# Factor rows written to DRAM and read back in lines, and adaptation tiles multiplied two at a visit

## The chip, the cores and the metric

The kernel runs on one core of a Trainium2 chip. The metric is device time in microseconds (us) for one execution; the median of three runs counts. TensorE (PE) multiplies matrices, VectorE (DVE), ScalarE (ACT) and GpSimd (POOL) work on vectors, SyncE (SP) issues most of the DMA transfers. PSUM is the memory into which TensorE writes, here eight banks of 128 x 512 fp32.

## The reference

Two transformer blocks are chained, each with a depth of 2, on 256 tokens of width 1024, all in fp32. The first block is a stack of feed-forward, mixer, feed-forward. The second block is modulated by a conditioning vector `c` (for the tokens) and `c_ctx` (for 256 tokens of context):

```python
def ada_chunks(cvec, w, b):
    m = jax.nn.silu(cvec) @ w + b          # w: 1024 x 6144, for each layer
    return jnp.split(m[..., None, :], 6, axis=-1)

def second_block(x, c, ctx, c_ctx, w_ada, b_ada, norm_g, ...):
    h, hc = x, ctx                          # x: the first block's output, after rms_norm(x, final_norm)
    for layer in range(DEPTH):
        with_ctx = layer < DEPTH - 1
        sh_m, sc_m, gt_m, sh_f, sc_f, gt_f = ada_chunks(c, w_ada[layer], b_ada[layer])
        csh_m, csc_m, cgt_m, csh_f, csc_f, cgt_f = ada_chunks(c_ctx, w_ada[layer], b_ada[layer])
        ...                                 # even layer: gMLP and neighbourhood attention; odd: attention
        h = h + gt_m * rms_norm_2(y, g_post_m)
        f = conv_ffn(modulate(h, g_pre_f, sh_f, sc_f), w_up[layer], conv_w[layer], conv_b[layer], w_down[layer])
        h = h + gt_f * rms_norm_2(f, g_post_f)
        if with_ctx:                        # the same for hc, with cgt_m and cgt_f
            ...
    return h
```

A factor row is such a vector of 1024 values that multiplies every token: `gt_m * g_post_m` and `gt_f * g_post_f` for the tokens and the context, and `final_norm`, which closes the first block.

## The kernel before

All of the kernel is one program, written by hand for each engine; the order of the instructions on each engine is fixed, and semaphores tie the engines together. Weights come as tiles of 1 MB (128 x 2048 fp32) by SyncE into three slots; ScalarE rounds each to a high part (L1267), VectorE makes the low part (L1929), and TensorE multiplies with both (`mm`, L549 and L550). The same is done to activations, so an fp32 product costs TensorE three passes of fewer bits.

In order of time: layer 0 and layer 1 of the first block, each feed-forward (`ffn1`), mixer, feed-forward (`ffn2`); then the second block's layer 0 (`even`, with the context) and its convolutional feed-forward (`conv_ffn`), then layer 1 (`odd`) and its convolutional feed-forward. A feed-forward of the first block (`ffn`, L836) runs over j = 0 to 10: TensorE multiplies a tile of "gate" and one of "up" into two pairs of banks each out of three pairs; VectorE sums their parts (L2028), ScalarE takes silu (L1381), VectorE multiplies; then the "down" product runs over n = 0 to 10 (`down_tokens`).

**The adaptation.** `w_ada` is 48 tiles of 1 MB. Twelve are summed on GpSimd and only finished by TensorE (`row_sums`, L673). The other 36 are "fills" (L656): TensorE multiplies one with narrow stationary operands of 32 columns, in four strips of the array that share a bank, 16 records in the profile. Fills stand between the products of the first block, at the steps j that `ADA_AT` (L69) names in the four feed-forwards, and at five places in each mixer. Row sums stand where `SUMS_AT` says, in the third feed-forward behind j = 4. A tile of `w_ada` has one of two buffers. ScalarE's `fill` (L1282), at the same j, waits until TensorE has done fill f and then issues the load of tile f + 2 on its own DMA queue (L1288).

When the last fill of a layer is in, VectorE makes the columns of `mod` from the sums (`modulation`): the vector that scales a channel then stands across 128 partitions, 8 columns for 1024 channels. A factor that multiplies token by token is wanted as a row instead, the same in all 128 partitions. For that there is `gains`, for six keys: "final", m00 and m01 (mixer of layer 0, tokens and context), f00 and f01 (feed-forward of layer 0, the same), m10 (mixer of layer 1). For each half of a row VectorE writes a diagonal of the columns (`gain_diagonals`, L2377), TensorE multiplies it with a constant full of 1/256 (L729, one fp32 product that shows as two records of 512 columns) into a bank, and ScalarE copies it out times 256 (L1598):

```python
            def gains(key, banks):
                for h, b in enumerate(banks):
                    claim(b)
                    pe.wait_ge(*gain_diag[key, h])
                    mm(ps[b][:, :], const("mean256"), gain_diags[key][h], True, True).then_inc(
                        *product.tick(("gain", key, h)))
                    freed[b] = gain_row[key, h]
```

TensorE does "final" in the "down" of the fourth feed-forward (`ctx_last`, L1220, n = 9), m00 in even attention's loop at n = 2 ahead of `value(1)`, m01 behind that loop, f00 and f01 in `conv_ffn` of layer 0 behind the steps j = 3 and 5, m10 in `odd` (L1209). VectorE reads the rows where a block's output is normed and added (L2400, L2425) and, for "final", at L2472. In that "down" also the context's norm is made (`stat`, `spread`, `ctx_tokens`), and the context's tokens are turned.

Of the kernel before, what the change touches and what calls it, by code (L numbers as in the profile page):

```python
# [7 lines left out]
F = mybir.dt.float32  # L8
# [49 lines left out]
class Counting:  # L58


    def any(self, *args, **kw):
# [7 lines left out]
ADA_AT = {("ffn1", 0): (2, 4, 6, 7, 8, 9, 10), ("ffn2", 0): (1, 3, 5, 7, 9, 10),  # L69
          ("ffn1", 1): (1, 3, 5, 7, 9), ("ffn2", 1): (0, 1, 2, 4, 5, 6, 7, 8)}  # L70
# [29 lines left out]
def program(nc, a, out):  # L100
    with ExitStack() as ctx:
# [31 lines left out]

        signals = []
# [12 lines left out]
        bias_in = [signal(f"bias_in{i}", 16) for i in range(4)]  # L147

# [4 lines left out]
        half, shifted, gain_row, table = (signal(n) for n in ("half", "shifted", "gain_row", "table"))  # L153
# [7 lines left out]
        gain_diag, y_out, shifted_low = (signal(n) for n in ("gain_diag", "y_out", "shifted_low"))  # L161
# [140 lines left out]
        def ln_col(t):  # L302
# [25 lines left out]
        ropes_flat = ropes[:, :, :].rearrange("p a t -> p (a t)")  # L328
# [3 lines left out]
        gain_diags = {"final": (T(2), T(3)), ("m", 0, 0): (T(0), T(1)), ("m", 0, 1): (big[:, 10240:10752], big[:, 10752:11264]),  # L332
                      ("f", 0, 0): (cb[:, 512:1024], ropes_flat), ("f", 0, 1): (cb[:, 512:1024], ropes_flat),
                      ("m", 1, 0): (cb[:, 1792:2304], ropes_flat)}

        def gain_columns(key, h):
            if key == "final":
                return v("final_norm", 4 * h, 4)
            c = 8 * {"m": 2, "f": 5}[key[0]] + 4 * h
            return mod[:, key[1], c:c + 4, key[2]]  # L340
# [5 lines left out]
        conv_banks = [[0, 3, 4, 7, 1, 5, 6, 2], [2, 3, 4, 5, 6, 7, 0, 1]]  # L346
# [195 lines left out]
        def tensor(pe):  # L542
# [293 lines left out]
            def ffn(tag, l, then, aside={}):  # L836
                s = (tag, l)
                x_waits = [[x_low[s, "x", k]] for k in range(8)]
                for j in range(11):
# [9 lines left out]
                    if j in ADA_AT[s]:  # L849
                        fill()  # L850
# [186 lines left out]
            def even():  # L1037
# [54 lines left out]
                gains(("m", 0, 1), (6, 7))  # L1092
# [6 lines left out]
            def conv_ffn(l, streams, first_aside, aside, down_aside):  # L1099
# [21 lines left out]
                for j in range(1, 11):  # L1121
# [5 lines left out]
                    if j in aside:  # L1127
                        gains(aside[j], banks())
                conv_down(s, l, streams, down_aside)

            def odd():
# [77 lines left out]
                gains(("m", 1, 0), (0, 1))  # L1209
# [4 lines left out]
            C = ("pre", 0, 1)  # L1214

# [4 lines left out]
            def ctx_last():  # L1220
                ctx_tokens(3)
                gains("final", (5, 6))

            for l in range(DEPTH):
# [4 lines left out]
                else:  # L1229
                    ffn("ffn2", l, None, {2: lambda: stat(C, 3, 5, summed[C]), 3: lambda: spread(C, 4, 6, normed[C, 3]),  # L1230
# [6 lines left out]
                     {3: ("f", 0, 0), 5: ("f", 0, 1)},  # L1237
# [3 lines left out]
            conv_ffn(1, (0,), {}, {}, {})  # L1241
# [19 lines left out]
        def scalar(act):  # L1261
# [107 lines left out]
            def ffn(tag, l, aside={}, beside_down={}):  # L1369
# [3 lines left out]
                for j in range(11):  # L1373
# [10 lines left out]
                    if j in ADA_AT[s]:  # L1384
                        fill()
# [212 lines left out]
            def gains(key, banks):  # L1598

                for h, b in enumerate(banks):  # L1600
                    act.wait_ge(*product["gain", key, h])
                    act.activation(gain_rows[key][h], ps[b][:, :], ACT.Copy, scale=256.0).then_inc(
                        *gain_row.tick((key, h)))
# [45 lines left out]
            def even():  # L1649
# [48 lines left out]
                def between(n):  # L1698
                    if n == 2:
                        gains(("m", 0, 0), (4, 5))  # L1700
                        value(1)
# [1253 lines left out]
```

## Time and profile before

| | us |
|---|---|
| median of three runs | 1947.53 |
| lowest and highest run | 1947.40, 1951.94 |
| the profiled execution | 1947.76 |
| its span, first to last instruction | 1945.9 |
| TensorE busy in the span | 1904.0 |
| VectorE busy | 1288.2 |
| ScalarE busy | 921.6 |
| GpSimd busy | 252.2 |

The span is 1.9 us shorter than the time of the same execution. TensorE is busy for 98% of it, at a granted clock of 0.994 on average. TensorE's records overlap: a record's duration reaches beyond the start of the next, so costs are read from start to start. The share of the DMA engines in use is about 0.7 in the first block and 0.2 to 0.45 in the second.

### The profile page before, as it was taken

The numbers are of one execution on the slowest core, as the hardware profiler recorded it, in microseconds if no ns is written. First come the engines' busy times: TensorE is split into PE (matmuls) and PEld (weight loads), VectorE is DVE, ScalarE is ACT, GpSimd is POOL, SyncE is SP. The second block draws the span as 40 slices with busy tenths as digits, with TensorE's granted clock in tenths as the row PEclk, the third lists the DMA queues.
The fourth block names the chain that finished last, engine by engine and source line by source line (L and its number), as shares of the span: only waits on it lengthen the run. The fifth ranks groups of instructions, "written<-read, shape, count | busy, mean of one in ns | idle before, by whom it ended". The sixth has DMA issues, their size and how long they took to land.

```text
span 1945.9 us, 28598 instructions
## 1 busy us (share of the span) xinstructions
PE 1904.0 (98%) x11826; PEld 1625.7 (84%) x11826; DVE 1288.2 (66%) x1670; ACT 921.6 (47%) x1299; POOL 252.2 (13%) x174
## 2 busy tenths in 40 slices
PE   7999999999999999999999999999999999989998
PEld 6888969888888888888889878988888889679997
DVE  5776796776677768776764464765554367757774
ACT  5334565334433455643464265533343255755553
POOL 0000007743757300000000110000000000000000
PEclk9999999999999999999999999999999999999999
DMA  7676436776577642776442311322223223024452
GB/s 278 238 273 226 184 128 243 268 257 250 204 266 256 235 173 88 267 277 238 152 173 87 108 45 66 109 87 108 87 87 108 90 84 119 13 87 174 174 195 87
DMA packets 46065, 320.62 MB, mean 165 GB/s; under 512 B 5232, under 2 KB 5360, under 8 KB 7920
## 3 DMA queue, kind: packets, MB, share of 16 engines
q1 hardware_dynamic: 39024, 270.09, 38.6%
q10 hardware_dynamic: 5184, 36.11, 4.8%
q0 software_dynamic: 1728, 12.58, 1.7%
q8 instruction: 95, 1.56, 0.3%
q14 instruction: 34, 0.28, 0.0%
HBM read 317.72 MB, written 1.05 MB: 164 GB/s over the span
## 4 chain that ended last, share of the span: by engine, by line
PE 91%; DVE 5%; ACT 3%; issue 1%; DMA 0%; DVEq 0%; ACTq 0%
PE ps L550 88%; DVE s_wl L1929 1%; PE ps L912 1%; ACT s_wh L1267 1%; DVE s_big L2220 1%; PE ps L769 0%; PE ps L746 0%; PE ps L874 0%; DVE s_st L2159 0%; ACT s_big L1437 0%; DVE s_tmp L2449 0%; DVE s_tmp L2028 0%; DVE ps L2153 0%; DVE s_X L2425 0%; DMA s_X<-in_x 0%
## 5 line engine op out<-in xcount | busy, mean ns | idle before, releaser
L550 PE MATMUL ps<-s_xx,s_wh 128*128 128x512 f32 (+1 forms) x3328 | 898.7, 348 | 11.3 <-DVE s_wl L1999 10.1
L1929 DVE TENSOR_TENSOR s_wl<-s_raw,s_wh 128x2048 fp32r<-128x2048 f32 x213 | 493.2, 2317 | 291.7 <-ACT s_wh L1267 291.5
L550 PE MATMUL ps<-s_xx,s_wl 128*128 128x256 f32 (+1 forms) x2208 | 670.6, 304 | 0.4 <-DVE s_xx L2452 0.4
L550 PEld LDWEIGHTS ps<-s_xx,s_wh 128*128 128x128 f32 x3328 | 579.9, 190 | 103.9 <-DVE s_wl L1999 10.4
L1267 ACT ACTIVATE s_wh<-s_raw 128x2048 fp32r<-128x2048 f32 x213 | 403.9, 1906 | 114.3 <-PE ps L550 110.9
L550 PEld LDWEIGHTS ps<-s_xx,s_wl 128*128 128x128 f32 x2208 | 419.5, 190 | 19.7 <-issue 3.2
L550 PE MATMUL ps<-s_wh,s_hl 128*128 128x512 f32 (+1 forms) x608 | 232.6, 383 | 0.9 <-DVE s_hl L2021 0.5
L550 PE MATMUL ps<-s_wh,s_hh 128*128 128x512 f32 (+1 forms) x608 | 230.0, 378 | 0.0
L550 PE MATMUL ps<-s_wl,s_hh 128*128 128x512 f32 (+1 forms) x608 | 229.9, 378 | 0.0
L550 PE MATMUL ps<-s_wh,s_xx 128*128 128x256 f32 x928 | 179.4, 287 | 0.0
L1381 ACT ACTIVATE s_tmp<-s_tmp 128x512 f32<-128x512 f32 x44 | 27.8, 632 | 297.3 <-DVE s_tmp L2046 297.3
L2776 POOL TENSOR_SCALAR s_X<-s_X,s_big 128x256 f32<-128x256 f32 x96 | 147.9, 1555 | 74.4 <-DMA s_X<-in_w_ada 74.4
L550 PEld LDWEIGHTS ps<-s_wh,s_xx 128*128 128x128 f32 x928 | 148.2, 191 | 5.0 <-issue 4.1
L550 PE MATMUL ps<-s_xx 128*128 128x512 f32 (+1 forms) x832 | 140.9, 327 | 0.0
L550 PEld LDWEIGHTS ps<-s_wh,s_hl 128*128 128x128 f32 x608 | 114.4, 188 | 25.8 <-issue 4.1
L550 PEld LDWEIGHTS ps<-s_xx 128*128 128x128 f32 x832 | 121.5, 189 | 16.0 <-issue 1.2
L550 PEld LDWEIGHTS ps<-s_wh,s_hh 128*128 128x128 f32 x608 | 114.3, 188 | 21.5
L550 PEld LDWEIGHTS ps<-s_wl,s_hh 128*128 128x128 f32 x608 | 114.4, 188 | 20.8 <-issue 0.2
L550 PE MATMUL ps<-s_wl,s_xx 128*128 128x256 f32 x464 | 131.2, 283 | 0.0
L1751 ACT ACTIVATE s_tmp<-ps,s_vec 128x512 f32<-128x512 f32 (+1 forms) x88 | 56.2, 670 | 153.9 <-PE ps L550 153.7
L2028 DVE TENSOR_REDUCE s_tmp<-ps 128x256 f32<-128x512 f32 x176 | 113.4, 683 | 7.1 <-PE ps L550 7.0
L2561 DVE SCALAR_TENSOR_TENSOR s_tmp<-ps,s_vec,s_tmp 128x510 f32<-128x510 f32 (+1 forms) x88 | 52.0, 612 | 89.7 <-ACT s_tmp L1751 89.6
(241 smaller groups left out, 1877.1 us busy)
## 6 DMA issues: line engine op xcount, KB each, us to landing
s_raw<-in_ffn_down SPq DMA_DIRECT2D x44, 1024.0 KB, 4.7
s_raw<-in_w_up SPq DMA_DIRECT2D x44, 1024.0 KB, 4.7
s_raw<-in_ffn_gate SPq DMA_DIRECT2D x43, 1024.0 KB, 4.9
s_raw<-in_ffn_up SPq DMA_DIRECT2D x43, 1024.0 KB, 4.8
s_big<-in_w_ada ACTq DMA_DIRECT2D x34, 1024.0 KB, 5.0
s_raw<-in_w_down SPq DMA_DIRECT2D x22, 1024.0 KB, 4.8
s_raw<-in_w_in SPq DMA_DIRECT2D x18, 1024.0 KB, 4.8
s_X<-in_w_ada POOLq DMA_DIRECT2D x12, 1024.0 KB, 6.6
```

The costliest lines, as they stand in the source:

```text
L550: return pe.matmul(o, lhsT, rhs, start=start, stop=stop, skip_group_check=True)
L912: m = pe.transpose(ps[b][:, 128 * c:128 * c + 128], A.e(u, i)[:, 128 * c:128 * c + 128], const("ident"))
L1267: act.activation(wide(wh, u), raw[:, u % SLOTS, :].rearrange("p (k n) -> p k n", k=8), ACT.Copy).then_inc(*w_high.tick(u))
L1381: act.activation(T(j % 2), T(j % 2), ACT.Silu).then_inc(*gated.tick((s, j)))
L1751: act.activation(pair(T(t))[:, sl, :], pair(ps[b][:, :])[:, sl, :], ACT.Identity, bias=v("conv_b_2", 44 * l + f), scale=v("conv_w_2", 132 ...
L1929: dve.tensor_tensor(wide(wl, u), raw[:, u % SLOTS, :].rearrange("p (k n) -> p k n", k=8), f32(wide(wh, u)), SUB).then_inc(*w_low.tick(u))
L2028: dve.tensor_reduce(t[:, 256 * c:256 * c + 256], ps[b][:, :].rearrange("p (s t) -> p t s", s=2), AX, ADD).then_inc(*added.tick((s, part, j ...
L2220: i = dve.scalar_tensor_tensor(out=yc[:, c, :], in0=src, scalar=wk, in1=yc[:, c, :], op0=MUL, op1=ADD)
L2561: dve.scalar_tensor_tensor(out=T3[:, sl, 1:256], in0=P3[:, sl, 0:255], scalar=v("conv_w_2", f), in1=T3[:, sl, 1:256], op0=MUL, op1=ADD).th ...
L2776: pool.tensor_scalar(rows[:, k, :], rows[:, k, :], strip_c[:, k, 0:1], None, MUL).then_inc(*multiplied.tick((f, k)))
```

## The change

Two things are changed.

The factor rows are no longer made by a product with a diagonal. In the "down" of the fourth feed-forward, at n = 2 behind `stat`, TensorE turns the columns of all six keys with four transposes into one bank (`gain_lines_`): 16 lines of 128 values for layer 0's mixer, 16 for its feed-forward, 8 for layer 1's mixer and 8 for "final". ScalarE copies them to SBUF and writes them to a DRAM tensor of the kernel's own (`gain_lines_out`, four DMAs). For each key ScalarE's `gains` later issues two DMAs that read lines of 512 bytes into all 128 partitions (four lines per partition and DMA, 256 KB each), when the rows' buffer is free and the lines are written. VectorE waits for the load (`gain_in`) in place of ScalarE's copy (`gain_row`). ScalarE issues "final" in the "down" of the fourth feed-forward at n = 8, ahead of the context's first tokens, m00 and f01 in even attention's loop at n = 2, m01 there at n = 8, f00 in layer 0's `conv_ffn` at j = 3, m10 in `odd` behind the copies of the values. The diagonals, their products and ScalarE's copies are gone, and with them the turns of the bank rotation in `conv_ffn` that they took; `conv_banks` is reordered to fit.

The fills of the four feed-forwards stand at fewer steps, two at most of them. The mixers' five single fills each stay as they are, and so does `SUMS_AT`.

```diff
-ADA_AT = {("ffn1", 0): (2, 4, 6, 7, 8, 9, 10), ("ffn2", 0): (1, 3, 5, 7, 9, 10),
-          ("ffn1", 1): (1, 3, 5, 7, 9), ("ffn2", 1): (0, 1, 2, 4, 5, 6, 7, 8)}
+ADA_AT = {("ffn1", 0): {2: 1, 4: 2, 6: 2, 8: 2}, ("ffn2", 0): {1: 2, 4: 2, 7: 2}, ("ffn1", 1): {1: 1, 4: 2, 7: 2},
+          ("ffn2", 1): {1: 2, 3: 2, 5: 2, 7: 2}}
...
+        gain_lines = aux[0:16, 0, :]
+
+        def gain_halves(key):
+            i, s, n = {"final": (3, 0, 1), ("m", 0, 0): (0, 0, 2), ("m", 0, 1): (0, 1, 2), ("f", 0, 0): (1, 0, 2),
+                       ("f", 0, 1): (1, 1, 2), ("m", 1, 0): (2, 0, 1)}[key]
+            lines = gain_dram[i, 0:8 * n, :].rearrange("(o k s) p -> o k s p", o=1, s=n)[:, :, s, :]
+            return [(gain_rows[key][h].rearrange("p (k n) -> p k n", n=128),
+                     lines[:, 4 * h:4 * h + 4, :].to_broadcast([128, 4, 128])) for h in range(2)]
...
-            def gains(key, banks):
-
-                for h, b in enumerate(banks):
-                    claim(b)
-                    pe.wait_ge(*gain_diag[key, h])
-                    mm(ps[b][:, :], const("mean256"), gain_diags[key][h], True, True).then_inc(
-                        *product.tick(("gain", key, h)))
-                    freed[b] = gain_row[key, h]
...
-                    if j in ADA_AT[s]:
+                    for _ in range(ADA_AT[s].get(j, 0)):
                         fill()
...
+            def gain_lines_():
+
+                claim(4)
+                pe.wait_ge(*modulated[0])
+                pe.wait_ge(*modulated[1])
+                for i, (l, c) in enumerate(((0, 16), (0, 40))):
+                    pe.transpose(ps[4][0:16, 128 * i:128 * i + 128], mod[:, l, c:c + 8, :].rearrange("p k s -> p (k s)"),
+                                 const("ident"))
+                pe.transpose(ps[4][0:8, 256:384], mod[:, 1, 16:24, 0], const("ident"))
+                pe.transpose(ps[4][0:8, 384:512], v("final_norm", 0, 8), const("ident")).then_inc(*product.tick("gain lines"))
+                freed[4] = gains_copied[256]
...
-                    ffn("ffn2", l, None, {2: lambda: stat(C, 3, 5, summed[C]), 3: lambda: spread(C, 4, 6, normed[C, 3]),
+                    ffn("ffn2", l, None, {2: lambda: (stat(C, 3, 5, summed[C]), gain_lines_()), 3: lambda: spread(C, 4, 6, normed[C, 3]),
...
+            def gain_lines_out():
+                for n, at in ((16, slice(0, 256)), (8, slice(256, 512))):
+                    act.wait_ge(*product["gain lines"])
+                    act.activation(gain_lines[0:n, at], ps[4][0:n, at], ACT.Copy).then_inc(*gains_copied.tick(at.start))
+                act.wait_ge(*gains_copied[256])
+                for i, n in ((0, 16), (1, 16), (2, 8), (3, 8)):
+                    act.dma_start(gain_dram[i, 0:n, :], gain_lines[0:n, 128 * i:128 * i + 128]).then_inc(*gains_out.tick(0))
+
+            def gains(key, free):
+
+                act.wait_ge(*free)
+                act.wait_ge(*gains_out[0])
+                for rows, written in gain_halves(key):
+                    act.dma_start(rows, written).then_inc(*gain_in[key].tick(0))
...
-                        gains(("m", 0, 0), (4, 5))
+                        gains(("m", 0, 0), mixed["even", "u", 3])
+                        gains(("f", 0, 1), mixed["even", "u", 3])
                         value(1)
+                    if n == 8:
+                        gains(("m", 0, 1), masked["even", 5, 1])
...
-                dve.wait_ge(*gain_row[B, 1])
+                dve.wait_ge(*gain_in[B][0])
```

## Rows read from the trace of the kernel before

**Rows 1.** The page's chain that ended last, share of the span by engine

```profile
PE 91%; DVE 5%; ACT 3%; issue 1%; DMA 0%; DVEq 0%; ACTq 0%
```

**Rows 2.** Table by stretch, layer 0's `conv_ffn`: length; busy PE, PEld, DVE, ACT, POOL; PEclk, DMA, GB/s

```profile
1225.00:1580.00 355.00, 355.00 (x1666) 296.63 (x1665) 183.95 (x197) 130.27 (x149) 0.00 (x0) 1.00 0.28 97
```

**Rows 3.** Timeline of PE at f00: start, duration (us), instruction, records; idle before in brackets

```profile
1317.77 0.61 PE L550 MATMUL ps<-s_xx,s_wh 128*128 128x512 f32 x2
1318.22 1.02 PE L550 MATMUL ps<-s_cb,s_ca 128*128 128x512 f32 x2
...
1319.54 0.79 PE L550 MATMUL ps<-s_xx,s_wl 128*128 128x512 f32 x1
1320.17 0.40 PE L550 MATMUL ps<-s_xx,s_wh 128*128 128x512 f32 x1
```

**Rows 4.** A piece of the chain, and ScalarE's timeline, in even attention; a DMA issue on ScalarE

```profile
1159.80 1.20 DVE s_big L2379 x2
...
1162.41 1.08 ACT L1452 ACTIVATE s_tmp<-ps 128x512 f32<-128x512 f32 x2 [0.20 <-PE ps L912]
...
56.47 0.34 ACTq L1288 DMA_DIRECT2D s_big<-in_w_ada  x1
```

**Rows 5.** Timelines of ACT, DVE and PE about the closing norm of the first block

```profile
998.62 1.07 ACT L1595 ACTIVATE s_X<-ps 128x512 f32<-128x512 f32 x2
...
1019.23 2.08 DVE L2472 SCALAR_TENSOR_TENSOR s_X<-s_X,s_hcol,s_tmp 128x512 f32<-128x512 f32 x3
...
1025.09 2.29 DVE L1929 TENSOR_TENSOR s_wl<-s_raw,s_wh 128x2048 fp32r<-128x2048 f32 x1
...
1030.42 1.04 PE L746 MATMUL ps<-s_ca,s_big 128*128 128x128 f32 x8
```

**Rows 6.** Timeline of ACT behind n = 2 of the fourth feed-forward's "down"

```profile
967.58 0.63 ACT L1366 ACTIVATE s_hh<-s_big 128x512 fp32r<-128x512 f32 x1 [2.68 <-PE ps L550]
```

**Rows 7.** ScalarE's DMA queue (packets, MB, share), and its loads of `w_ada` (count, KB, us to landing)

```profile
q10 hardware_dynamic: 5184, 36.11, 4.8%
...
s_big<-in_w_ada ACTq DMA_DIRECT2D x34, 1024.0 KB, 5.0
```

**Rows 8.** Timeline of PE about the first fill

```profile
50.38 0.28 PE L550 MATMUL ps<-s_xx,s_wl 128*128 128x256 f32 x1
50.59 1.07 PE L550 MATMUL ps<-s_big 128*32 128x256 f32 x16
51.59 0.50 PE L550 MATMUL ps<-s_xx,s_wh 128*128 128x512 f32 x1
51.93 0.28 PE L550 MATMUL ps<-s_xx,s_wl 128*128 128x256 f32 x1
```

**Rows 9.** Timeline of PE about a row-sum visit

```profile
571.82 0.28 PE L550 MATMUL ps<-s_xx,s_wl 128*128 128x256 f32 x1
...
572.16 0.28 PE L550 MATMUL ps<-s_xx,s_wl 128*128 128x256 f32 x1
572.37 0.64 PE L550 MATMUL ps<-s_big 128*32 128x256 f32 x8
572.94 0.50 PE L550 MATMUL ps<-s_xx 128*128 128x512 f32 x1
```

**Rows 10.** Timeline of PE at the start of the first feed-forward's "down"

```profile
149.68 0.47 PE L550 MATMUL ps<-s_wh,s_hl 128*128 128x512 f32 x1 [0.38 <-DVE s_tmp L2028]
```

**Rows 11.** Timelines of DVE and PE there in the second feed-forward, then in the third

```profile
445.62 1.28 DVE L2028 TENSOR_REDUCE s_tmp<-ps 128x256 f32<-128x512 f32 x2
...
450.33 0.50 PE L550 MATMUL ps<-s_wh,s_hl 128*128 128x512 f32 x1
...
640.89 1.28 DVE L2028 TENSOR_REDUCE s_tmp<-ps 128x256 f32<-128x512 f32 x2
...
644.27 0.40 PE L550 MATMUL ps<-s_xx,s_hl 128*128 128x512 f32 x1
```

**Rows 12.** Timeline of DVE inside the fourth feed-forward's loop

```profile
933.01 0.69 DVE L2028 TENSOR_REDUCE s_tmp<-ps 128x256 f32<-128x512 f32 x1 [1.37 <-PE ps L550]
```

More of the change, by code:

```diff
@@ L147, in program @@
         bias_in = [signal(f"bias_in{i}", 16) for i in range(4)]
+        gains_out, gains_copied = signal("gains_out", 16), signal("gains_copied")
+        gain_in = {key: signal("gain_in_" + "".join(map(str, key)), 16) for key in
+                   ("final", ("m", 0, 0), ("m", 0, 1), ("f", 0, 0), ("f", 0, 1), ("m", 1, 0))}
         product = signal("product")
@@ L152, in program @@
         gated, copied, exped, turned = (signal(n) for n in ("gated", "copied", "exped", "turned"))
-        half, shifted, gain_row, table = (signal(n) for n in ("half", "shifted", "gain_row", "table"))
+        half, shifted, table = (signal(n) for n in ("half", "shifted", "table"))
         evened = signal("evened")
@@ L160, in program @@
         modulated, angle, centred, mixed = (signal(n) for n in ("modulated", "angle", "centred", "mixed"))
-        gain_diag, y_out, shifted_low = (signal(n) for n in ("gain_diag", "y_out", "shifted_low"))
+        y_out, shifted_low = (signal(n) for n in ("y_out", "shifted_low"))
         biased, cleared = (signal(n) for n in ("biased", "cleared"))
@@ L1383, in ffn @@
                     high_after(u + 1)
-                    if j in ADA_AT[s]:
+                    for _ in range(ADA_AT[s].get(j, 0)):
                         fill()
@@ L1596, in ctx_tokens @@
                     *copied.tick(("ctx tokens", i)))
[L1598 to L1603, printed above, removed]
+            def gain_lines_out():
[10 more added lines that the diff above has]
+                    act.dma_start(rows, written).then_inc(*gain_in[key].tick(0))
             def bound_squares(B, b, bank, earlier=None):
@@ L1780, in conv_ffn @@
                     if j in aside:
-                        gains(aside[j], [rotation[(r[0] + c) % 8] for c in range(ns)])
-                        r[0] += ns
+                        gains(aside[j], y_out[("m", 0, 1), 3])
                 for n, (j, q) in enumerate(order_):
@@ L1890, in scalar @@
             mixer(1)
-            ffn("ffn2", 1, {}, {1: ctx_squares, 2: ctx_root} | {
+            ffn("ffn2", 1, {}, {1: ctx_squares, 2: lambda: (ctx_root(), gain_lines_out())} | {
                 p + 3: lambda p=p: ctx_spread(p) for p in range(4)} | {
-                    8: lambda: (ctx_tokens(0), ctx_tokens(1)),
-                    10: lambda: (ctx_tokens(2), ctx_tokens(3), gains("final", (5, 6)))})
+                    8: lambda: (gains("final", x_low[("pre", 0, 1), 3]), ctx_tokens(0), ctx_tokens(1)),
+                    10: lambda: (ctx_tokens(2), ctx_tokens(3))})
             even()
@@ L2375, in vector @@
             C, F0, P0 = ("pre", 0, 1), ("final", 0, 0), ("pre", 0, 0)
-            def gain_diagonals(key, *halves):
-                for h in halves:
-                    dve.tensor_tensor(gain_diags[key][h].rearrange("p (k n) -> p k n", n=128),
-                                      const("ident").unsqueeze(1).to_broadcast([128, 4, 128]),
-                                      gain_columns(key, h).unsqueeze(2).to_broadcast([128, 4, 128]), MUL).then_inc(
-                                          *gain_diag.tick((key, h)))
             def ctx_sums():
@@ L2470, in even @@
                     dve.wait_ge(*scaled[F0, "r"])
-                    dve.wait_ge(*gain_row["final", b // 2])
+                    dve.wait_ge(*gain_in["final"][0])
                     dve.scalar_tensor_tensor(out=piece(b), in0=piece(b), scalar=Rc[:, b % 2:b % 2 + 1],
@@ L2543, in even, with conv_ffn @@
                 low_after(uo[3])
-            def conv_ffn(l, streams, aside, chain):
+            def conv_ffn(l, streams, chain):
                 s = ("conv", l)
@@ L2711, in vector @@
             mixer(1)
-            def final_gains():
-                dve.wait_ge(*x_low[C, 3])
-                gain_diagonals("final", 0, 1)
             ffn("ffn2", 1, {10: lambda: modulation(0)}, {0: lambda: modulation(1), 1: ctx_sums, 2: ctx_root} | {
-                p + 3: lambda p=p: ctx_spread(p) for p in range(4)} | {8: final_gains})
+                p + 3: lambda p=p: ctx_spread(p) for p in range(4)})
             even()
```

41 lines of the change are left out of this document (8 added, 33 removed).

## The prediction

> **What bounds the kernel now.** I read the chain that ended last first: TensorE carries 91% of the span [rows 1], so a microsecond saved on TensorE counts where the other engines can follow it. The table of busy time by stretch says where that is: in the convolutional feed-forward of layer 0 TensorE is busy for all of its 355 us, VectorE for 184 and ScalarE for 130 [rows 2]. There every removed TensorE instruction comes back whole. After that I went through TensorE's timeline for the pieces that the change touches, and for each I looked up which engine is late next. DMA engines are never the chain.
>
> The profiled execution took 1947.76 us, 0.23 above the median of the three runs (1947.53). The sum is made against the profiled time and 0.23 is taken off at the end.
>
> **Part A, the factor rows.** Each of the six keys costs TensorE two fp32 products with 512 columns. In layer 0's feed-forward two ordinary products start in 0.45 us, 0.23 each. From the first product of the factor rows (1318.22) to the second ordinary one behind them (1320.17) 1.95 us pass where one ordinary product would have taken 0.23: a key costs 1.72 us [rows 3]. The other five stand between other neighbours and have the same two products, so 6 x 1.72 = 10.3 us of TensorE go. I take all of it as path: f00 and f01 lie in the gap-free stretch [rows 2], "final" and m10 among products that wait for nothing, and m00 ahead of a long stretch of TensorE work (the gMLP values) for which VectorE waits. Copies on ScalarE and diagonals on VectorE go too; apart from one pair they lie beside TensorE and are worth nothing.
>
> That pair is m01's, inside even attention: its two diagonals take 1.20 us and are a piece of the chain [rows 4]. But ScalarE, next in line, waited only 0.20 us for what hung on them before it ran on without a gap, so their removal gives 0.20. In the same place (n = 8) ScalarE now issues two DMAs. One issue takes 0.34 us on its queue; at 56.47 it began while an activation was running, so that it can be hidden [rows 4]. The pair costs between 0 and 0.68; I take the middle, 0.35. Net: 0.15 lost, between 0.5 lost and 1.2 gained (all of the diagonals). m10's two issues stand in the same way between two ScalarE steps of odd attention; they replace two copies that took as long, and I book nothing, at worst 0.5. Behind the two waits of each call (buffer free, lines written) stand attention's exponentials; both events are long past there.
>
> The new lines cost TensorE four transposes with 16 or 8 stationary columns. No row shows that shape. Eight transposes of 128 columns are busy 1.04 us [rows 5], so four take 0.52; if a narrow stationary operand makes TensorE go in and out of another shape as a fill does (0.34, worked out below), 0.86; if narrow ones are faster, 0.4. I take 0.6, nearest to the plain row. ScalarE's two copies and four writes fall into the 2.68 us for which it waits for TensorE there [rows 6]; without that cover the writes alone would cost 4 x 0.34 = 1.4 us. The wait for the product holds up nothing else, as ScalarE would wait for TensorE anyway.
>
> The new transfers are six pairs of 256 KB in lines of 512 B. "final" has the shortest cover: it is issued where ScalarE copies the context's first tokens (998.62), and VectorE wants it at 1019.23. VectorE's norm behind it ends at 1025.09, and TensorE wants its result at 1030.42 [rows 5]. That is 20.6 us to the first user and 5.3 more until TensorE stands. No row shows a load in lines of 512 B. One ada load of 1 MB lands in 5.0 us [rows 7]; half of that amount should land in less, so I take nothing, and price the other end among the rivals. The other five pairs are issued a stage of the kernel ahead of their use.
>
> A sum: 10.3 - 0.6 - 0.15 = 9.55 us.
>
> **Part B, two fills at a visit.** Between the last ordinary product before a fill and the first behind it 1.21 us pass (50.38 to 51.59); over a row-sum visit, which has half as many records (8 for 16), 0.78 (572.16 to 572.94) [rows 8, 9]. Half a fill so costs 0.43 and a whole one 0.86. The visit in all costs 1.20: from 50.38 to 51.93 it is 1.55, against 0.34 to 0.35 for a step between like products without a visit (571.82 to 572.16). So 1.20 - 0.86 = 0.34 us belong to the visit and not to the fill. (Rows 8 and 9 show it only by difference; from 0.2 to 0.45 would fit their grain.) Visits saved: first feed-forward 7 to 4, second 6 to 3, third 6 to 3 (its row-sum visit at j = 4 now stands right behind fills), fourth 8 to 4: 3 + 3 + 3 + 4 = 13, or 4.4 us of TensorE.
>
> The Trainium skill, "TensorEngine Tiling (Array Packing)", section Instruction Overhead, speaks against this: it puts about 60 cycles of overhead on each matmul. By that rule the surplus would go with the products, which stay as many, and B would save nothing; the difference between 16 and 8 records, which leaves 0.34 us over, is against it. The rival on B has its chance for this too.
>
> Not all of the 4.4 us is path. At the end of the first feed-forward TensorE already stands still for 0.38 us for VectorE's reduce [rows 10]: VectorE's loop sets the end there, and the 1.0 us of three visits only lengthens that wait. I book 0. In the second the reduce is over by 446.90 and TensorE begins "down" at 450.33, in the third by 642.17 and 644.27 [rows 11]: 3.4 and 2.1 us of slack, more than the 1.0 to be saved in each. In the fourth VectorE waits 1.37 us for TensorE inside the loop [rows 12], so 4 x 0.34 = 1.36 comes back. B: 1.0 + 1.0 + 1.35 = 3.35 us, from 0 to 4.4.
>
> A visit now needs two ada loads landed. They are issued by ScalarE one behind the other after the last visit, over 20 us earlier, and take 5.0 us each [rows 7]: at worst some 10. They go out in pairs beside SyncE's weight loads, which have three slots ahead; I book nothing.
>
> **Sum.** 9.55 + 3.35 = 12.9. 1947.76 - 12.9 = 1934.86, and 0.23 less for a median: **1934.6 us**.
>
> **Rivals.**
> 1. B is lost: the surplus goes with the products, or VectorE's loop takes it in the second to fourth feed-forward as it does in the first. For it: the wait at the end of the first [rows 10]. Against: the slack of [rows 11, 12]. 9.55 saved: 1938.0.
> 2. More comes back: VectorE's loop in the first feed-forward does follow TensorE, and gives 1.0 more; with all of m01's diagonals (1.2 instead of -0.15) it would be 15.2 saved: 1932.3. With the 1.0 alone, 1933.6. For it: the wait at the end is a single short one. Against: ScalarE's 0.20.
> 3. The change frees TensorE and the time doesn't come: m00 and m01 stand at attention, whose loop goes by VectorE and ScalarE [rows 4]. Had these taken both keys' 3.44 us and B were lost too, 6.1 would be saved: 1941.4, and with the writes uncovered about 1943. Against: after m00 VectorE waits for TensorE, not the other way.
> 4. Slower: the 512 B lines of "final" land late. Mechanism: a transfer's time goes by packets, not bytes. Queue q10 had 5184 packets for 36 MB, 144 to the MB, landing in 5.0 us [rows 7]; 1024 lines at that price take 36 us, land at 1034.2, and TensorE loses 1034.2 - 1019.2 - 5.3 = 9.7 us; if weight loads take half of the engines' time, 71 us, and it loses 45, which makes the kernel 32 slower (some 1980). It decides the sign from 20.6 + 5.3 + 12.9 = 38.8 us after the issue. VectorE, which waits in order, would also hold up the low parts of weights behind it (1025.09, [rows 5]). Against: a 512 B packet carries a fourteenth of the bytes of those 7 KB packets. The Trainium skill, "DMA: Bandwidth & Descriptors", Specifications, names 512 B as the least size for line rate; by it the lines would be on time. No row here shows this size.
>
> **How the numbers follow.** A measurement of this kernel tells 0.3% (5.8 us) from no change: faster is below 1941.7. The forecast has a chance of 0.62, rival 1 of 0.13, rival 2 of 0.11, rival 3 of 0.09 (two thirds of it at the threshold or above), rival 4 of 0.05 (four fifths of it on the slow side). Faster: 0.62 + 0.13 + 0.11 + 0.03 = 0.89; slower 0.04; within 0.3%: 0.07. The lower end of the range is rival 2 in full, 1932; the upper end takes the worst of every bounded cost without B: 10.3 - 0.86 - 0.5 - 0.5 = 8.4 saved, 1939, and one more for the scatter of runs: 1940.
>
> **What would show it.** The fp32 factor products and their VectorE diagonals are gone; fills come as one group of 32 records, some 0.86 us longer than one; the wait at the end of the first feed-forward grows from 0.4 to about 1.4 us and the ends of the others stay without one. TensorE's records in layer 0's feed-forward end 3.4 us sooner relative to its start. VectorE's idle time ahead of the final norm does not name a DMA. Wrong would be: a wait of VectorE for a load of factor rows; a gap on ScalarE at n = 8 of even attention that holds up the exponentials; weight loads that land late beside paired ada loads.

## The result, and the profile after

The changed kernel took 1931.99 us (median of four runs, 1930.47 to 1934.38) beside 1948.51 for the kernel before: a ratio of 0.9913, 95% interval 0.9901 to 0.9926. That is 16.5 us faster where 12.9 were forecast, a hundredth of a microsecond below the lower end of the range. With the eight runs that came later beside experiments the changed kernel has a median of 1933.3 (twelve runs, 1930.3 to 1936.0), so that about one microsecond of the first figure is luck. Times of both kernels scatter by 5 to 7 us from run to run; part of the reason is found below.

The page of the changed kernel: its span, TensorE's busy time, and the chain that ended last by engine ([rows 1] is the last for before).

```profile
span 1928.7 us, 28546 instructions
...
PE 1884.9 (98%) x11806; PEld 1621.3 (84%) x11806; DVE 1281.4 (66%) x1658; ACT 916.3 (48%) x1289; POOL 251.0 (13%) x174
...
PE 85%; DVE 9%; ACT 3%; issue 2%; DMA 0%; ACTq 0%; DVEq 0%
```

The span is 17.2 us shorter and TensorE's busy time 19.1. TensorE still has the chain. VectorE's share of it went from 5% to 9%, but it is 8% in the second profile of the kernel before, so little is to be read from it.

Where the time went is read at TensorE's first product of each "down", and at the first product of the fourth feed-forward. From the timeline of the kernel before come 149.68 [rows 10], 450.33 and 644.27 [rows 11], and these two:

```profile
814.75 0.40 PE L550 MATMUL ps<-s_xx,s_wh 128*128 128x512 f32 x1
...
950.01 0.39 PE L550 MATMUL ps<-s_wh,s_hl 128*128 128x512 f32 x1
```

The same points in the changed kernel:

```profile
149.34 0.47 PE L553 MATMUL ps<-s_wh,s_hl 128*128 128x512 f32 x1 [0.79 <-DVE s_tmp L2036]
...
449.02 0.40 PE L553 MATMUL ps<-s_wh,s_hl 128*128 128x512 f32 x1
...
641.14 0.47 PE L553 MATMUL ps<-s_xx,s_hl 128*128 128x512 f32 x1
...
810.73 0.40 PE L553 MATMUL ps<-s_xx,s_wh 128*128 128x512 f32 x1
...
943.01 0.40 PE L553 MATMUL ps<-s_wh,s_hl 128*128 128x512 f32 x1
```

| stretch | saved by its end | saved in it | forecast |
|---|---|---|---|
| first feed-forward | 0.34 | 0.34 | 0 |
| mixer, second feed-forward | 1.31 | 0.97 | 1.0 |
| its down, third feed-forward | 3.13 | 1.82 | 1.0 |
| its down, mixer of layer 1 | 4.02 | 0.89 | 0 |
| fourth feed-forward | 7.00 | 2.98 | 1.35 |
| all behind it (part A) | 17.2 | 10.2 | 9.55 |

The second line and part A came out nearly as forecast. The second line alone proves little, since that stretch, mixer included, differs by more than 2 us between profiles of one kernel (below). From the first fill of the second feed-forward to its "down" it is steadier: 108.73 us in all three profiles with single fills and the row sums in place (this one and two that follow), 107.84, 107.84 and 107.82 in the three of the changed kernel, so that the pairs save 0.9 there. The surplus stands in the third and fourth feed-forward, and a little in a mixer. A visit is not to blame: the timeline has a row of 32 records for a pair of fills.

```profile
605.59 1.93 PE L553 MATMUL ps<-s_big 128*32 128x256 f32 x32
607.45 0.50 PE L553 MATMUL ps<-s_xx,s_wh 128*128 128x512 f32 x1
```

From its first record to the next ordinary product 1.86 us pass, against 1.00 for one fill [rows 8]: the second fill costs 0.86, and the 0.34 of a visit is saved once, as forecast. What else changed shows between the visits. A step j of these loops has 32 times two products (one of 512 columns, one of 256). In the kernel before, from the first ordinary product behind one visit to the next visit two steps j later (64 such pairs, the last 0.21 us ahead of the visit as in [rows 8]):

```profile
585.24 0.50 PE L550 MATMUL ps<-s_xx,s_wh 128*128 128x512 f32 x1
...
608.04 1.07 PE L550 MATMUL ps<-s_big 128*32 128x256 f32 x16
```

(608.04 - 0.21 - 585.24) / 64 = 0.353 us for two products. In the changed kernel, from behind the visit at j = 4 to the one at j = 7 (96 pairs):

```profile
569.81 2.37 PE L553 MATMUL ps<-s_big 128*32 128x256 f32 x40
572.10 2.23 PE L553 MATMUL ps<-s_xx 128*128 128x512 f32 x11
```

(605.59 - 0.21 - 572.10) / 96 = 0.347. The first pairs behind a visit are slower than the rest; from the ninth on the two paces are 0.3533 and 0.3467, so that the same ordinary products go 1.9% faster. The granted clock is 1.00 in both stretches.

**Part A in the profile.** The DMA issues of the changed kernel (count, KB, median us to landing):

```profile
s_aux<-gain_dram ACTq DMA_DIRECT2D x6, 256.0 KB, 3.6
s_tmp<-gain_dram ACTq DMA_DIRECT2D x4, 256.0 KB, 3.7
s_cb<-gain_dram ACTq DMA_DIRECT2D x2, 256.0 KB, 5.2
```

The view of that DRAM tensor gives the spread over all of its loads:

```profile
DMA to landing us min/median/max: 3.0/3.6/5.5
```

Not all of them went in packets of 512 bytes. For "final" and m10 the four lines of a half lie next to each other in DRAM, and the trace has them as one packet of 2 KB, 128 to a load; the lines of the other four keys alternate with another key's and went as 512 packets to a load. The two loads of "final" (990.9 to 995 us) and of m01 (1147 to 1151.4):

```profile
DMA packets 310, 0.61 MB, mean 148 GB/s; under 512 B 44, under 2 KB 44, under 8 KB 300
...
DMA packets 1056, 0.52 MB, mean 119 GB/s; under 512 B 32, under 2 KB 1056, under 8 KB 1056
```

A load of "final" landed in 3.0 to 3.1 us, of m10 in 3.2 to 3.7, of m01 in 3.3 to 3.6, of f00 in 3.5 to 3.9, and the four of m00 and f01, issued one behind the other, in 4.2 to 5.5.

"final" had 20 us. None of VectorE's waits behind the fourth feed-forward names a load. The transposes that make the lines cost TensorE 0.44 us: they begin at 957.44, and the product behind them at 957.79 goes on to the next in 0.32 where others take 0.23.

```profile
957.44 0.38 PE L1211 MATMUL ps<-s_ca,s_mod 128*16 128x128 f32 x2
957.66 0.27 PE L1213 MATMUL ps<-s_ca,s_mod 128*8 128x128 f32 x1
957.77 0.27 PE L1214 MATMUL ps<-s_ca,s_vec 128*8 128x128 f32 x1
957.79 0.48 PE L553 MATMUL ps<-s_wh,s_hl 128*128 128x512 f32 x1
958.11 0.39 PE L553 MATMUL ps<-s_wl,s_hh 128*128 128x512 f32 x1
```

ScalarE's timeline at n = 8 of even attention: the two issues run while exponentials run, and ScalarE's next idle time is for TensorE.

```profile
1147.12 0.69 ACT L1436 ACTIVATE s_big<-ps,s_st 128x512 f32<-128x512 f32 x1
1147.18 0.93 ACTq L1610 DMA_DIRECT2D s_aux<-gain_dram  x2
1147.71 0.19 ACT L1436 ACTIVATION_READ_ACCUMULATOR s_big<-ps,s_st 128x1 f32 x1
1148.21 0.63 ACT L1701 ACTIVATE s_xx<-s_big 128x512 fp32r<-128x512 f32 x1 [0.31 <-PE ps L553]
```

In odd attention the two issues are not quite hidden: ScalarE's first exponential behind them starts 0.33 us late. Whether TensorE's path lost anything by it is not shown.

```profile
1647.44 0.82 ACTq L1610 DMA_DIRECT2D s_aux<-gain_dram  x2
1648.31 0.69 ACT L1436 ACTIVATE s_big<-ps,s_st 128x512 f32<-128x512 f32 x1 [0.33 <-issue]
```

Layer 0's `conv_ffn` shows part A by itself. Between the same two products on either side of f00 and f01 (length; busy PE, PEld, DVE, ACT, POOL; PEclk, DMA, GB/s; before, then changed):

```profile
1253.15:1474.07 220.92, 220.92 (x968) 181.51 (x967) 125.56 (x132) 84.91 (x90) 0.00 (x0) 1.00 0.28 100
...
1241.18:1458.58 217.40, 217.40 (x961) 180.05 (x959) 122.99 (x128) 82.98 (x86) 0.00 (x0) 1.00 0.30 104
```

3.52 us are saved where the prediction has 2 x 1.72 = 3.4.

**Loads of `w_ada`** in pairs landed later than single ones: 6.4 us at the median and 13.4 at most, against 5.0 and 8.4 before. In the changed kernel's three profiles no product of TensorE waits for one; in B alone and in single_mid (both below) one does, for 0.5 and 0.7 us, in the mixer of layer 1.

### The profile page after: what moved, and what is told of

Read it like the earlier page. It is cut to its first block, busy times and chain, and to the rows that moved or that the text cites. A ratio compares the mean times of both kernels' runs of the same rounds, so it can differ in the third digit from the quotient of the medians.

```text
span 1928.7 us, 28546 instructions
## 1 busy us (share of the span) xinstructions
PE 1884.9 (98%) x11806; PEld 1621.3 (84%) x11806; DVE 1281.4 (66%) x1658; ACT 916.3 (48%) x1289; POOL 251.0 (13%) x174
## 4 chain that ended last, share of the span: by engine, by line
PE 85%; DVE 9%; ACT 3%; issue 2%; DMA 0%; ACTq 0%; DVEq 0%
PE ps L553 83%; DVE s_wl L1937 3%; ACT s_wh L1266 1%; DVE s_tmp L2036 1%; DVE s_big L2228 1%; PE ps L906 1%; DVE s_xx L1937 1%; PE ps L763 0%; PE ps L740 0%; DVE s_tmp L2054 0%; ACT s_big L1436 0%; DVE s_tmp L2450 0%; DVE s_X L2426 0%; DVE s_X L2123 0%; DVE s_big L2059 0%
```

## The experiments

**The parts alone, and both kernels again.** The four were measured together. Part A alone is the changed kernel with the old single fills in the new form of the table:

```diff
-ADA_AT = {("ffn1", 0): {2: 1, 4: 2, 6: 2, 8: 2}, ("ffn2", 0): {1: 2, 4: 2, 7: 2}, ("ffn1", 1): {1: 1, 4: 2, 7: 2},
-          ("ffn2", 1): {1: 2, 3: 2, 5: 2, 7: 2}}
+ADA_AT = {("ffn1", 0): {j: 1 for j in (2, 4, 6, 7, 8, 9, 10)}, ("ffn2", 0): {j: 1 for j in (1, 3, 5, 7, 9, 10)},
+          ("ffn1", 1): {j: 1 for j in (1, 3, 5, 7, 9)}, ("ffn2", 1): {j: 1 for j in (0, 1, 2, 4, 5, 6, 7, 8)}}
```

Part B alone is the kernel before with the new table and, on TensorE and ScalarE:

```diff
-                    if j in ADA_AT[s]:
+                    for _ in range(ADA_AT[s].get(j, 0)):
                         fill()
```

> Part A alone: the factor rows go through DRAM, the fills stay one at a visit. Theory 1 (part B was mis-sized: the step of the ordinary products in the feed-forwards is also reset at each visit, and the pairs of visits left it at 0.347 us per two products in the third and fourth feed-forward where it was 0.353): A gives about 10.3 us (1938.2), and its step in those two stays at 0.353. Theory 2 (A was mis-sized, by its loads or its freed engines): A gives 13 us or more (below 1936). Theory 3 (the extra is scatter from run to run, the step being a lottery that each run draws): some runs of this kernel differ by 3 to 4 us from others, and the profile can show either step.

> Part B alone: fills in pairs, the factor rows as before. Theory 1: about 6.5 us saved (1942.0), 0 in the first feed-forward, 1.0 in the second, 1.8 in the third and 3.0 in the fourth, with the step at 0.347 us in the latter two. Theory 2: 3.4 us (1945.1) and a step of 0.353. Theory 3: the step changes from run to run, and times spread by 3 to 4 us.

> The kernel before, unchanged, profiled once more. Theory 1: the same step of products as in its first profile, stage by stage (0.353 us per two products behind every fill, 0.347 behind the row sums in the third feed-forward), and 1947.5 to 1949.5. Theory 3: another step in some stage, by which its time moves.

> The changed kernel, unchanged, profiled once more. Theory 1: 0.347 us per two products again from the visit with the row sums in the third feed-forward and through the fourth, 0.353 in the first and second; 1930.5 to 1932. Theory 3: another step in some stage, by which its time moves between 1930.5 and 1934.4.

| | median us | lowest to highest | ratio to before (95%) |
|---|---|---|---|
| kernel before, 14 runs | 1948.74 | 1946.09 to 1953.09 | |
| part A alone | 1939.48 | 1937.92 to 1940.62 | 0.9950 (0.9935 to 0.9965) |
| part B alone | 1942.15 | 1939.42 to 1946.36 | 0.9966 (0.9951 to 0.9981) |
| before again | 1948.31 | 1945.98 to 1949.12 | 0.9994 (0.9985 to 1.0004) |
| changed again | 1933.27 | 1930.46 to 1935.34 | 0.9918 (0.9903 to 0.9933) |

By the ratios A saves 9.7 us (6.8 to 12.7) and B 6.6 (3.7 to 9.5). A is as forecast; the excess is B's. By the times alone this would be weak, since B's interval begins inside its forecast of 0 to 4.4; the steps below say it more sharply. Theory 2 falls by its own number: A alone does not come below 1936. The profile of B alone is that of its longest run (1946.36).

The steps, worked out from each timeline as above, for every stretch between visits:

| | third, j = 1 to 4 | third, behind j = 4 | fourth, behind its first visit |
|---|---|---|---|
| before, before again, A alone | 0.353 | 0.347 for one j, then 0.353 | 0.353 |
| B alone | 0.353 | 0.347 | 0.353 |
| changed, first profile | 0.353 | 0.347 | 0.347 |
| changed again | 0.353 | 0.347 | 0.353 |

In the third feed-forward the step goes by the kernel: wherever the row sums stand alone (before) or behind a pair (changed), 0.347 follows; each single fill sets it back to 0.353, and a pair keeps it. In the fourth it differs between two profiles of one kernel, so theory 1 was wrong to count on it there: it is drawn anew. The view of the fills' records (first and last start) shows what the draw is worth; the first row is the changed kernel's first profile, the second its second.

```profile
L553 PE MATMUL ps<-s_big x128: 379/379/404, 834.3 to 908.6; 128*32 128x256 f32 x128
...
L553 PE MATMUL ps<-s_big x128: 379/379/404, 835.2 to 910.8; 128*32 128x256 f32 x128
```

The same eight fills and the 192 pairs between them take 74.3 us in one and 75.6 in the other; 192 x 0.0066 = 1.3. Over the whole loop, from the first product of the fourth feed-forward to its "down" (before; changed, first profile; changed again; columns as above):

```profile
814.75:950.01 135.26, 135.20 (x845) 112.32 (x844) 93.14 (x100) 53.98 (x46) 0.00 (x0) 1.00 0.63 233
...
810.73:943.01 132.28, 132.23 (x845) 111.88 (x843) 93.21 (x100) 53.92 (x46) 0.00 (x0) 1.00 0.64 239
...
811.69:945.58 133.89, 133.84 (x844) 112.77 (x843) 93.18 (x100) 53.94 (x46) 0.00 (x0) 1.00 0.64 236
```

With pairs and the old step 1.37 us are saved, which is the forecast of the visits alone (1.35); the quicker step gives 1.61 more. The clock is 1.00 in all three.

Not only visits of fills and row sums change the step. In the fourth feed-forward four products of 24 columns (for the columns of `mod`) stand between j = 9 and j = 10. In the kernel before the step is 0.353 ahead of them and 0.347 behind them, in the changed kernel's first profile the other way round (before, then changed):

```profile
938.46 0.52 PE L550 MATMUL ps<-s_pick,s_tmp 128*128 128x24 f32 x4
938.82 0.48 PE L550 MATMUL ps<-s_xx,s_wh 128*128 128x512 f32 x1
...
931.25 0.52 PE L553 MATMUL ps<-s_pick,s_tmp 128*128 128x24 f32 x4
931.62 0.49 PE L553 MATMUL ps<-s_xx,s_wh 128*128 128x512 f32 x1
```

From there to "down" are 32 pairs: (950.01 - 938.82) / 32 = 0.350 and (943.01 - 931.62) / 32 = 0.356, the slower first pairs included. A loop also starts at either step with no visit in it so far: ahead of its first fill the first feed-forward went at 0.347 in the first profile of the kernel before and at 0.353 in the second, while the third and the fourth went at 0.347 ahead of a first visit at j = 1 in every profile.

**Does the visit set the step?** Three edits, beside one that cuts fills in halves:

```diff
-           ("ffn1", 1): {4: 40, 18: 44}, ("ffn2", 1): {}}
+           ("ffn1", 1): {9: 40, 18: 44}, ("ffn2", 1): {}}
```

This edit in the changed kernel is sums_apart; in the kernel before it is before_sums9. In single_mid:

```diff
-("ffn1", 1): {1: 1, 4: 2, 7: 2},
+("ffn1", 1): {1: 1, 4: 2, 7: 1, 9: 1},
```

> The changed kernel with the row sums of the third feed-forward moved from j = 4 (behind a pair of fills) to j = 9, a visit of their own. Theory 1 (a visit sets the step of the ordinary products that follow: 8 or 40 records leave it at 0.347 us per two products, 16 at 0.353, 32 leave it as it was): 0.353 from j = 1 to j = 9 and 0.347 only behind it; with one more visit 0.3 + 160 x 0.0066 = 1.4 us more than the changed kernel in this loop. Theory 2 (the step is a matter of the stage, of GpSimd's or DMA work beside it, not of the visits): 0.347 from j = 4 on as in the changed kernel, and 0.3 us more.

> The changed kernel with the last pair of fills of the third feed-forward (j = 7) taken apart into single visits at j = 7 and j = 9. Theory 1: 0.347 us from j = 4 to j = 7 and 0.353 behind the single fill: 0.3 + 128 x 0.0066 = 1.1 us more in this loop. Theory 2: 0.347 throughout, 0.3 us more.

> The kernel before with the row sums of the third feed-forward moved from j = 4 to j = 9, right behind the single fill there: a visit of 24 records. Theory 1: 0.353 us behind every visit of 16 (also from j = 4 to 5, where it was 0.347), 0.347 behind the visit of 24 if odd multiples of 8 are what counts; time as before within 0.5 us (a visit less, 0.3 gained). Theory 2: 0.347 from j = 4 to 5 as before.

In sums_apart the pair at j = 4 leaves the step at 0.353: from 572.50 to the next visit at 606.60 it is (606.60 - 0.21 - 572.50) / 96.

```profile
572.50 1.68 PE L553 MATMUL ps<-s_xx 128*128 128x512 f32 x8
...
606.60 1.93 PE L553 MATMUL ps<-s_big 128*32 128x256 f32 x32
```

Behind its visit of eight records at 631.27 it was 0.347. In single_mid the step was 0.347 up to the single fill at j = 7 and (632.08 - 0.21 - 609.27) / 64 = 0.353 behind it:

```profile
609.27 0.50 PE L553 MATMUL ps<-s_xx,s_wh 128*128 128x512 f32 x1
...
632.08 1.07 PE L553 MATMUL ps<-s_big 128*32 128x256 f32 x16
```

Both are what theory 1 said and theory 2 did not: in the same stage, with the same products, the visit decides. As times: single_mid took 1935.44, ratio 0.9927 (0.9913 to 0.9942), too near the changed kernel's for its 1.1 us to be told. The two kernels with the later row sums can't be compared by their time at all: sums_apart took 1959.82 and before_sums9 1974.36, since GpSimd, which can't put its next group of rows in place before TensorE has taken the last, fell behind, and TensorE stood still for it:

```profile
PE ps L553 <- POOL s_big L2775: 23.5, 1, 23.5
```

That wait was in none of my expectations. In before_sums9 the visit of 24 records (a fill and the row sums) left 0.353 behind it: "odd multiples of 8" is wrong.

**Halves of fills.** TensorE's `fill` is split in two halves of four products each, and the loops have their own table of halves:

```diff
+HALVES_AT = {("ffn1", 0): {2: 2, 4: 4, 6: 4, 8: 4}, ("ffn2", 0): {0: 1, 2: 3, 4: 4, 7: 4},
+             ("ffn1", 1): {1: 3, 4: 3, 7: 4}, ("ffn2", 1): {0: 1, 2: 3, 4: 4, 6: 4, 8: 4}}
...
```

> The changed kernel with fills cut in halves of 8 records, placed so that the second to fourth feed-forward begin with a visit of 8 or 24 records and go on with 24 and 32. Theory 1: 0.347 us per two products from the first visit on in all three loops; two visits more (0.6), 320 x 0.0066 = 2.1 saved in the second, little in the third (VectorE has no slack left there), 2.1 in the fourth against its profiles at 0.353 and nothing against those at 0.347: about 3 us below the mean of the changed kernel, some 1929.5, with less scatter. Theory 2: steps as in the changed kernel, and 0.6 us more.

1935.89 us, ratio 0.9935 (0.9920 to 0.9950), and 0.353 behind every visit of all four loops, be it of 8, 24 or 32 (24 and the row sums). The rule by counts falls a second time. 0.6 us for two more visits and the lost step of the third and fourth feed-forward (1.1 and up to 1.7) would make 3.4 at most; it lies 2.6 above the median of the changed kernel.

**The order inside a visit, and row sums in another loop.** sums_first turns the two calls round, and sums_early moves the first row sums:

```diff
+                    if j in SUMS_AT[s]:
+                        row_sums(SUMS_AT[s][j])
                     for _ in range(ADA_AT[s].get(j, 0)):
                         fill()
-                    if j in SUMS_AT[s]:
-                        row_sums(SUMS_AT[s][j])
```

```diff
-           ("ffn2", 0): {13: 36},
+           ("ffn2", 0): {7: 36},
```

> The changed kernel with the order inside the visit at j = 4 of the third feed-forward turned round: the row sums (8 records) ahead of the two fills (32) instead of behind. Theory 1a (the whole visit, 40 records, sets the step): 0.347 us per two products behind it, and the time of the changed kernel. Theory 1b (what comes last sets it): the 32 records of fills leave it as the row sums just made it or as it was, and 0.353 shows behind it: 192 x 0.0066 = 1.3 us more. Theory 3 (a draw in each run): either, also in the fourth feed-forward.

> The changed kernel with the first row sums (rows 36 to 39) moved from the second feed-forward's down product to its j = 7, behind the pair of fills there: a visit of 40 records in place of one of 32 and one of 8. Theory 1: behind it 0.347 us per two products (0.353 before), 96 x 0.0066 = 0.6 saved, and 0.3 for the visit: 0.9 us below the changed kernel. GpSimd no longer waits 50 us for that visit. Theory 2 (the third feed-forward's step is a matter of that stage): 0.353 there, 0.3 saved. Theory 3: the step differs from run to run in the second feed-forward as it does in the fourth.

> The changed kernel unchanged, a third profile. Theory 1 with a draw at one place: in the third feed-forward 0.347 us per two products from j = 4 on, as in both profiles so far; in the fourth 0.347 or 0.353 throughout, a difference of 256 x 0.0066 = 1.7 us. Theory 3: the third changes too.

In sums_first the step behind the visit was 0.347 as before the turn: the order inside does not matter (theory 1a). In sums_early the visit of 40 records brought 0.347 to the second feed-forward, where every other profile shows 0.353 from the first visit on. It is not tied to the stage. These are one profile each. But neither kernel was faster: 1935.39 (ratio 0.9936, 0.9923 to 0.9950) and 1935.72 (0.9939, 0.9926 to 0.9953), beside 1933.34 for the changed kernel measured with them (0.9925, 0.9911 to 0.9939). The intervals overlap, so that slower is not shown either. TensorE's waits in sums_early say where the gain went:

```profile
PE ps L553 <- DVE s_tmp L2036: 2.9, 2, 1.7
...
PE ps L553 <- DVE s_hl L2029: 2.3, 2, 1.8
```

These are VectorE's reduce at the start of a "down" (1.7 us in one place, at 452.95, in the second feed-forward) and its low parts inside the third "down" (1.8 at most). VectorE's slack was used up. In sums_first the third "down" has the same two waits (0.8 and 1.6 us), though TensorE's own work is the changed kernel's; there GpSimd's work falls at other times beside VectorE's, and VectorE's operation on the last hidden values takes 1.49 us where it takes 1.29 in the changed kernel. That GpSimd is the cause was not tried.

The third profile of the changed kernel had 0.347 behind j = 4 in the third feed-forward, like both others, and in the fourth too. With sums_apart, single_mid, sums_first and sums_early, seven profiles of kernels with pairs in the fourth and the new rows show 0.347 six times and 0.353 once; B alone shows 0.353.

## Why the prediction was right or wrong

**Part A** was right in size and cause. 9.55 us were forecast; the kernel with A alone gives 9.7, and the profile 10.2 behind the fourth feed-forward. From the first product of that "down" to the end the four profiles with the old rows took 995.1 to 995.9 us and the nine with the new ones 985.5 to 986.0: 9.8 by their means. The parts that were bounded fell on the cheap side: the transposes cost 0.44 (0.6 taken), the two issues in even attention nothing that shows (0.35 taken), the two in odd attention 0.33 of ScalarE's time (nothing taken, 0.5 bounded). Rival 4 fell clearly, but not at "final", where the prediction set it: that key went in packets of 2 KB and not in lines of 512 B. The test is m01, whose 512 packets a load landed in 3.3 to 3.6 us; at the rival's price of 5.0 us for 144 packets they would have taken 18. So such a packet does not cost what one of 7 KB does. The Trainium skill, "DMA: Bandwidth & Descriptors", Specifications, names 512 B as the least size for line rate, and this trace agrees: 256 KB in packets of 512 B took 3.3 to 3.6 us at m01, and in packets of 2 KB 3.0 to 3.7 at "final" and m10.

**Part B's visits** were right. The trace gives 1.86 us for two fills at a visit against 1.00 for one, so 0.34 belongs to the visit. The Trainium skill's rule of some 60 cycles of overhead for each matmul ("TensorEngine Tiling (Array Packing)", Instruction Overhead), read as a surplus on every product, does not describe this: the products stayed as many and the time went. Its Key Properties say that a change of tiling mode drains TensorE. A surplus of 0.34 us for going in and out fits that, though the trace does not show the drain itself.

**The step that failed** is B's sum, "1.0 + 1.0 + 1.35 = 3.35 us, from 0 to 4.4". It took the time of the ordinary products between the visits as fixed, without a reason, and counted only the visits. Their pace changed: two products took 0.347 us where they had taken 0.353, in the third feed-forward behind the row sums and mostly in the fourth. In the third that is 160 more pairs at the quicker step, 160 x 0.0066 = 1.06 us: 1.0 forecast and 1.06 make 2.06; 1.82 were measured in the first profile, where 0.3 went ahead of "down" at j = 10, and 2.13 in both others. In the fourth it is up to 256 pairs, 1.7 us: 1.35 and 1.7 make 3.05, 2.98 measured; where the step stayed at 0.353 (changed again) it was 1.37. The bound of 4.4 was no bound, since it held one term only. The rows for it lay open: the kernel before has the quicker step for one j behind its row sums and the slower one behind every fill, and I read [rows 9] for the visit's cost and not for the pace on its two sides.

**The first feed-forward** gave 0.34 where I booked 0, and over more profiles it gave nothing: from its first fill to its "down" 98.6 to 99.1 us pass in three profiles with single fills (both of the kernel before, A alone) and in the three of the changed kernel alike. VectorE's loop does set that end, as forecast. The wait there is 0.38, nothing and 0.33 with single fills and 0.79, 0.73 and 1.17 in the changed kernel, not 1.4; the rest went ahead of it.

**The mixer of layer 1** gave 0.89 that no part of the change explains. Two profiles of the kernel before differ by 1.5 us in a mixer, so I put this down to scatter. The granted clock goes with it. In the mixers TensorE's clock falls to 0.5, the lower of its two levels (1.2 GHz), behind stretches in which TensorE waits for ScalarE (0.94 and 0.35 us shortly ahead of the fall at 772.8 in the changed kernel), and the time at that level differs from profile to profile. From the third "down" to the fourth feed-forward, and in it at the lower level (kernel before, then changed):

```profile
644.27:814.75 170.48, 167.63 (x1124) 142.75 (x1123) 129.75 (x202) 92.82 (x154) 10.46 (x8) 0.97 0.48 174
776.80:787.00 10.20, 9.68 (x62) 5.13 (x57) 10.20 (x25) 5.95 (x17) 0.00 (x0) 0.50 0.29 104
...
641.14:810.73 169.59, 166.28 (x1123) 142.56 (x1124) 129.10 (x203) 94.14 (x155) 23.19 (x14) 0.98 0.50 182
772.80:779.60 6.80, 6.44 (x36) 3.93 (x36) 6.80 (x20) 4.42 (x16) 0.00 (x0) 0.50 0.12 28
```

That the 3.4 us more at the lower level make the 0.89 is not shown; no run sets the clock.

**Faster**, given a chance of 0.89, came true, and rivals 1 and 3 are out: B's 3.35 was not lost to VectorE, and part A came back whole. Rival 2 names nearly the time that came (1932.3), but by another mechanism: the first feed-forward did not give the 1.0, and part A leaves no room for its 1.2 at m01. That its number fits is luck. That VectorE was near is shown by sums_early: the next microsecond of TensorE in the second feed-forward became a wait.

**What stays open.** What sets the step is not known. It holds between interruptions, and an interruption can change it. Of the visits, 16 records led to 0.353 from either step in all cases seen; 8 or 40 with the row sums led from 0.353 to 0.347 in all cases seen; 32 kept it, but for the first pair of the second feed-forward (always 0.353 behind it, with the products for the columns in the same visit) and of the fourth, which kept 0.347 or lost it; 24, and halves of fills, led to 0.353. The number of records alone does not say it (8 led to both), nor does their order. Nor is it the cause of all the scatter between runs: two profiles of the changed kernel with the same steps behind their visits differ by 2 us (1928.7 and 1930.7). They part in the stretch with layer 0's mixer, which has the full clock in the first profile and two falls to the lower level, 6.8 us together, in the third (changed; its third profile):

```profile
149.34:449.02 299.68, 293.46 (x1916) 251.88 (x1917) 227.16 (x298) 146.25 (x199) 98.63 (x66) 1.00 0.60 218
...
148.94:451.28 302.34, 296.85 (x1916) 253.62 (x1917) 229.09 (x298) 146.94 (x201) 92.90 (x66) 0.99 0.60 218
```

The second profile took 300.59 there with as much time at the lower level in one piece, so the amount alone does not say it. Over the twelve runs of the changed kernel, those with a mean granted clock of 0.995 or 0.996 took 1930.3 to 1933.5 us, those with 0.992 or 0.993 1933.5 to 1936.0.

## What to carry to other kernels

On an engine that is busy all the time, a small interruption has two prices: its own length and the pace at which the work behind it goes on. Read the pace on both sides of it, as start-to-start time over many repetitions, before the rest is called fixed. And before more is taken off the bound engine, look how much slack the next one has left: here sums_early freed TensorE in one more loop, and TensorE stood 1.7 us for VectorE at its end.

## What the runs showed of the hardware

- A regular stream of fp32 products of 512 and 256 columns ran at one of two paces, 0.3467 or 0.3533 us for two, at the same granted clock of 1.00. The pace was constant from one interruption of the stream to the next (visits with 32 stationary columns, four products of 24 columns); an interruption kept it or changed it, and at one place this differed between profiles of one kernel.
- Going over to narrow stationary operands and back cost TensorE 0.34 us a visit, however many products stood in it.
- A load of 256 KB that puts the same 2 KB into all 128 partitions took 3.0 to 3.7 us from issue to landing in packets of 2 KB and 3.3 to 3.9 in packets of 512 B, and 4.2 to 5.5 where four were issued one behind the other. An issue took 0.34 to 0.81 us of ScalarE's queue, hidden while an activation ran.
- In the mixers TensorE's granted clock fell to 0.5 for 0 to 14 us in all, differently from profile to profile; of one kernel's twelve runs those with the lower mean clock tended to be the longer.
